# Query/key weights loaded in halves ahead of x's second chunk, the first attention scores one pooling tile later, x's third chunk loaded two tiles later

**Profiler page.** How to read it: one execution, slowest core, us unless ns; L and a number is a source line. 1 busy time by engine, 2 the same in 40 slices (tenths; PEclk the granted TensorE clock), 3 DMA queues, 4 the chain that set the end, 5 groups by cost and what they waited for, 6 DMA issues and landing times.

```text
span 957.9 us, 16207 instructions; the slowest of 8 cores (953.3 to 957.9 us)
## 1 busy us (share of the span) xinstructions
PE 922.4 (96%) x4917; PEld 474.8 (50%) x5014; DVE 583.5 (61%) x1071; ACT 449.7 (47%) x831; POOL 205.6 (21%) x226
## 2 busy tenths in 40 slices
PE   3998999999999999999999999999999999999996
PEld 1454555666666654444444444444444444444443
DVE  6849756654433343665478878762866666664756
ACT  2274777677777742446435455650004455553000
POOL 5634745311121122555111111010000000000000
PEclk9999999999999999999999999999999999999999
DMA  9973100531412247574466763696426444540221
GB/s 143 178 136 56 38 21 25 95 62 37 77 35 50 48 121 138 144 175 113 128 127 142 166 127 75 163 196 107 154 78 157 78 86 67 89 66 1 99 100 66
DMA packets 31108, 94.91 MB, mean 99 GB/s; under 512 B 4896, under 2 KB 8352, under 8 KB 30256
## 3 DMA queue, kind: packets, MB, share of 16 engines
q0 software_dynamic: 12832, 52.70, 32.9%
q1 hardware_dynamic: 18192, 41.17, 13.2%
HBM read 125.11 MB, written 16.78 MB: 148 GB/s over the span
## 4 chain that ended last, share of the span: by engine, by line
PE 91%; DMA 3%; DVE 2%; issue 2%; ACT 1%; POOL 1%; DVEq 0%; ACTq 0%; POOLq 0%
PE ps L860 29%; PE ps L880 16%; PE ps L819 11%; PE ps L840 6%; PE ps L711 5%; PE ps L778 3%; PE ps L825 3%; PE ps L830 3%; PE ps L806 2%; PE ps L783 2%; PE ps L733 2%; PE ps L807 2%; PE ps L722 2%; DMA wqk<-wqk 2%; DMA wgu<-wgu 1%
## 5 line engine op out<-in xcount | busy, mean ns | idle before, releaser
L860 PE MATMUL ps<-x1T,wgu 128*128 128x512 bf16 x1378 | 308.8, 379 | 3.6 <-DMA wgu<-wgu 1.2
L860 PEld LDWEIGHTS ps<-x1T,wgu 128*128 128x128 bf16 x1408 | 137.4, 98 | 168.1 <-issue 3.6
L957 ACT ACTIVATE PT<-ps 128x512 bf16<-128x512 f32 (+1 forms) x288 | 153.7, 572 | 80.7 <-PE ps L783 55.5
L819 PE MATMUL ps<-xT,wm 128*128 128x512 bf16 x494 | 124.0, 379 | 1.0
L1002 ACT ACTIVATE abuf<-ps 128x512 f32<-128x512 f32 x88 | 52.6, 598 | 139.6 <-PE ps L860 134.4
L1215 DVE SCALAR_TENSOR_TENSOR cbuf<-abuf,small,cbuf 128x512 f32<-128x512 f32 x88 | 66.0, 750 | 84.8 <-ACT cbuf L1005 84.5
L1394 POOL DMA_DIRECT2D wgu<-wgu x44 | 23.7, 539 | 338.9 <-PE ps L860 338.9
L880 PE MATMUL ps<-wdb,hT 128*128 128x512 bf16 (+1 forms) x358 | 80.3, 372 | 0.4
L778 PE MATMUL ps<-q,k 72*128 72x256 bf16 x288 | 78.9, 274 | 1.1 <-ACT PT L957 0.8
L880 PE MATMUL ps<-wda,hT 128*128 128x512 bf16 (+1 forms) x354 | 79.4, 372 | 0.4
L1365 POOL TENSOR_TENSOR mix<-m,m 128x512 bf16<-128x512 f32 x32 | 41.4, 1293 | 175.9 <-DVE m L1156 175.9
(11 more groups left out here) (150 smaller groups left out, 1206.2 us busy)
## 6 DMA issues: line engine op xcount, KB each, us to landing
wgu<-wgu POOLq DMA_DIRECT2D x44, 512.0 KB, 5.9
wm<-wm POOLq DMA_DIRECT2D x16, 768.0 KB, 9.0
xres<-x SPq DMA_DIRECT2D x16, 512.0 KB, 6.7
x1s<-row SPq DMA_DIRECT2D x16, 512.0 KB, 3.3
row<-x1s SPq DMA_DIRECT2D x16, 512.0 KB, 4.5
out<-row SPq DMA_DIRECT2D x32, 256.0 KB, 2.0
wda<-wd POOLq DMA_DIRECT2D x5, 512.0 KB, 9.2
wdb<-wd POOLq DMA_DIRECT2D x3, 768.0 KB, 20.7
```

Source lines behind the costliest of these rows:

```text
L819: m = e.matmul(out[:, :], wm[w][:, 8 * q + dt, :], xc[c][:, dt, :], start=dt == 0, stop=dt == 7)
L860: m = e.matmul(out[:, :], wgu[n % 3][:, k, dt, :], x1T[half][:, dt, c * 512:(c + 1) * 512], start=dt == 0, stop=dt == 7)
L957: e.activation(out=PT[i % 6][:, 0:n], in_=ps[i % 2][:, 0:n], func=AF.Exp, scale=0.125).then_inc(exp_done, 1)
```

**Timings so far.**

| | before |
|---|---|
| time, median of 3 runs | 957.47 us (957.26 to 957.65) |
| the profiled execution's time | 959.49 us |
| its span, slowest core | 957.9 us |
| TensorE busy (PE) | 922.4 us, 96% |
| VectorE busy (DVE) | 583.5 us, 61% |
| TensorE's share of the chain that ended last | 91% |
| mean granted TensorE clock, cores 0 to 7 | 0.994 to 0.999 |

**Computes.**

```python
z = x @ w_in[l]
q = apply_rope(heads(z[..., :o0]), cos, sin)      # 8 heads of 64
k = apply_rope(heads(z[..., o0:o1]), cos, sin)
v = heads(z[..., o1:o2])
u_pool = z[..., o2:o3]
y_attn = moba_attention(q, k, v).transpose(0, 2, 1, 3).reshape(b, s, D_ATTN) @ w_branch_attn[l]
y_pool = multiscale_pool(u_pool, w_pool[l], pool_scale[l]) @ w_branch_pool[l]
mix = (g_attn * y_attn + g_pool * y_pool) @ w_out[l]
x = layer_norm(DEEPNORM_ALPHA * x + mix, ln1_g[l], ln1_b[l])
# then the gated MLP and the second layer_norm
```

**Patch.** The loads of weight tiles 1 and 2 are cut into two halves by hf, with a semaphore of their own for the second half, and stand ahead of x's second chunk in GpSimd's queue. TensorE's pairs come in a new order: (0,0), (0,1), (0,2), then (1,0) with (1,1), (1,2), (0,3), (1,3). VectorE's `halves` comes after the second pair and `spread` after the third. The first pooling tile stands alone ahead of the first scores, and x's third chunk is loaded behind it and the tile v(1, 0). SyncE's load of AM waits for the second half of weight tile 2.

```diff
     def proj():
         yield from rope_pairs(0, (0,))
+        yield from rope_pairs(0, (1,))
         put("halves")
-        yield from rope_pairs(0, (1,))
+        yield from rope_pairs(0, (2,))
         put("spread", 1)
         yield from rope_pairs(1, (0, 1))
-        for w in (2, 3):
-            yield from rope_pairs(0, (w,))
-            yield from rope_pairs(1, (w,))
+        yield from rope_pairs(1, (2,))
+        yield from rope_pairs(0, (3,))
+        yield from rope_pairs(1, (3,))
         put("ldrope", 2)
         for r in range(4):
             yield from v_tile(0, r)
         o.ring[:] = (2, 5, 6, 7)
+        yield from u_tile(0, 0)
+        past.add(("R", 0))
+        yield from v_tile(1, 0)
         put("ldx", 2)
-        past.add(("R", 0))
-        for g in range(4):
+        for g in range(1, 4):
             yield from u_tile(0, g)
             yield from v_tile(1, g)
         put("ldx", 3)
...
                 if d0 == 0:
-                    at.wait_ge(wqk_in[w], 16)
+                    if hf and w in (1, 2):
+                        at.wait_ge(wqkb_in[w - 1], 16)
+                    else:
+                        at.wait_ge(wqk_in[w], 16)
                     at.wait_ge(x_in[c], 16)
...
         e.dma_start(out=xc[0][:, 0:4, :], in_=xT_d[0][:, 0:4, :]).then_inc(x_in[0], 16)
+        e.dma_start(out=xc[0][:, 4:8, :], in_=xT_d[0][:, 4:8, :]).then_inc(xb_in[0], 16)
+        e.dma_start(out=wqk[1][:, 0, :, :], in_=wqk_d[1][:, 0, :, :]).then_inc(wqk_in[1], 16)
         rope_rows(0)
-        e.dma_start(out=xc[0][:, 4:8, :], in_=xT_d[0][:, 4:8, :]).then_inc(xb_in[0], 16)
+        e.dma_start(out=wqk[1][:, 1, :, :], in_=wqk_d[1][:, 1, :, :]).then_inc(wqkb_in[0], 16)
+        e.dma_start(out=wqk[2][:, 0, :, :], in_=wqk_d[2][:, 0, :, :]).then_inc(wqk_in[2], 16)
         e.dma_start(out=small[:], in_=small_d).then_inc(small_in, 16)
-        e.dma_start(out=wqk[1][:], in_=wqk_d[1]).then_inc(wqk_in[1], 16)
+        e.dma_start(out=wqk[2][:, 1, :, :], in_=wqk_d[2][:, 1, :, :]).then_inc(wqkb_in[1], 16)
+        e.dma_start(out=xc[1][:, 0:4, :], in_=xT_d[1][:, 0:4, :]).then_inc(x_in[1], 16)
         rope_rows(1)
-        e.dma_start(out=xc[1][:, 0:4, :], in_=xT_d[1][:, 0:4, :]).then_inc(x_in[1], 16)
         e.dma_start(out=xc[1][:, 4:8, :], in_=xT_d[1][:, 4:8, :]).then_inc(xb_in[1], 16)
-        e.dma_start(out=wqk[2][:], in_=wqk_d[2]).then_inc(wqk_in[2], 16)
         e.dma_start(out=wqk[3][:], in_=wqk_d[3]).then_inc(wqk_in[3], 16)
...
     def sync(e):
         at = Once(e)
-        at.wait_ge(wqk_in[1], 16)
+        at.wait_ge(wqkb_in[1], 16)
         e.dma_start(out=AM[:], in_=am_d).then_inc(am_in, 16)
```

More of the change, by code:

```diff
@@ L566, in sems @@
         return [sem(f"{name}{i}") for i in range(n)]
+    wqkb_in = sems("wqkb_in", 2)
     wqk_in, x_in, xb_in, rope_in, wm_in = sems("wqk_in", 4), sems("x_in", 4), sems("xb_in", 2), sems("rope_in", 4), sems("wm_in", 3)
```

**After the run.** Run time went up by 0.51%.

The changed kernel takes 962.76 us (median of 5 runs) against 957.47 us: 5.3 us more, ratio 1.0051 with a 95% interval of 1.0039 to 1.0062. It is slower, clear of noise. The medians here and in the experiments are over all executions of a kernel; the ratios leave out the few in which half of the cores or more ran at a lower granted clock and the time was 5 to 19% longer.

What follows compares the result with a forecast made beforehand. TensorE was taken to follow GpSimd's load queue until 20.4 us, then mostly its own work; query/key gained 1.5 us, later scores and load about zero, the rest kept it: 957.5 - 1.6 = 955.9 us, range 953.2 to 957.8.

Steps and rivals of the forecast that it cites:

- the step that was counted as zero: Attention behind query/key work: scores one tile later delay VectorE's normalisation about 1 us, pooling sums go ahead; about zero net.
- the gain of 1.5 us in the query/key stage: Start of the kernel: with the new load order, query/key work ends near 44.7 us, 1.5 us gained.
- The forecast's starting point: Query/key stage before the change: TensorE runs without a wait to 46.25 us, at granted clock 0.66 from 20 to 25.
- the slow stretch that the new order was to hide: TensorE at 20 to 25 us, clock 0.66: 14 matmuls take the time of about 22; would fall mostly into waits.
- the forecast start of 44.7 us: End of query/key work: 64 matmuls left at 31 us take 12.8 to 13.8 us, ending near 44.7.
- estimated at 31 us: GpSimd's load queue: the two halves of x's second chunk land near 27 and 31 us.
- the forecast rate: GpSimd's load queue: about 145 to 150 KB per us, used to estimate all landings in the new order.
- its two sources: Rate readings: x's second half and 128 KB of rotary rows in 4.36 us; 576 KB in the next 4.2.
- The count of 64 matmuls left then: Query/key stage: 48 first-chunk and 16 second-chunk matmuls done while waiting; 64 left at 31 us, taking 12.8 to 13.8 us.
- TensorE's work keeps what is gained or lost ahead of it: Rest of the span behind the attention: it is TensorE work and keeps the gain, 957.5 - 1.6 = 955.9 us.
- the later load of x's third chunk pays nothing: Load of x's third chunk, moved later: it has slack and pays nothing.
- The way to the other side that the prediction named: First chunk's last scores without projection tile: VectorE waits grow 3 us, with low clock; 959.5 us; slower given 0.10.

**Why the prediction was wrong.**

The forecast was 955.9 us, 1.6 us faster; the kernel takes 962.76 us against 957.47, 5.3 us slower, outside the range of 953.2 to 957.8.

The main cause is the step that was counted as zero. The prediction said that scores one tile later delay the normalisation by about 1 us but put the pooling sums ahead of it, which would balance. What the move put ahead was not the sums on GpSimd alone but also VectorE's subtraction that waits for them. VectorE works through its list in order, so it stood idle at the subtraction (1.44 us near 79 us, 4.92 us near 121 us) with masks and normalisations of the attention behind it, and TensorE waited 3.2 us and 1.6 us for those. With the scores moved alone, and loads and pairs as before, the kernel was 0.37% slower (961.86 us against 958.51); its time from the first v tile to the end was 913.9 us on the mean of the cores, against 910.1 before and 913.8 with the whole change. With the two subtractions of the widest window and their pooling matmuls one tile later, and the change otherwise whole, that time was 910.2 us, and the kernel took 959.38 us against 957.52: the 3.7 us came back, and the 0.16% that is left is as much as the new loads and pair order cost alone. Two things speak for the order of the list, and not for the idle time itself, as the cause: VectorE stood idle at all the subtractions for 20.7 us in the kernel before and for 21.4 in the changed one, a growth of only 0.7 us; and with the same two subtractions put one tile earlier in the kernel before, and nothing else changed, it took 967.06 us against 958.51. The Trainium skill, "PSUM — Partial Sum Buffer", section "Engine vs sequencer instructions", states that the queues of ScalarE, VectorE and GpSimd are strictly first in, first out; the trace agrees, with 4.92 us of idle VectorE at 121 us and a mask and a normalisation that start only behind the subtraction.

The second step that failed is the gain of 1.5 us in the query/key stage; by the profiles it is a loss of 0.5 us (the v stage, the first work behind the query/key pairs, starts at 45.0, 45.1 and 45.5 us on the mean of the cores in the three profiled kernels with the old loads, at 45.3 to 46.3 in the five with the new: 45.2 and 45.7 on the mean). The forecast's starting point, a v stage that starts at 46.25 us with a granted clock of 0.66 between 20 and 25 us, is that of the slowest core, and of no other: the other seven show 1.00 in that stretch, and the mean start was 45.0 us. The kernel before on core 0:

```profile
23.01 21.14 PE L711 MATMUL ps<-xT,wqk 128*128 128x512 bf16 x96 [0.32 <-DMA xT<-xT]
43.99 3.19 PE L722 MATMUL ps<-wv,xT 128*128 128x512 bf16 x14
```

There 96 matmuls ran without a wait from the landing of x's second chunk on, at full clock, so the slow stretch that the new order was to hide did not exist. Against the mean, the forecast start of 44.7 us was a gain of 0.3 us, not 1.5. The landings were late besides: the second half of x's second chunk was estimated at 31 us, and the seven cores that waited for it did so until 30.8 to 33.7 us, 32.0 on the mean. Most of that is the start: those seven cores began at 12.5 us on the mean, and the forecast counted from the 11.80 of one core. The 2880 KB that follow in the queue (three half chunks of x, four half weight tiles, the rotary rows of two chunks and `small`) then came at 148 KB per us, which is the forecast rate, although one of its two sources does not give it: 576 KB in the 4.24 us from 16.16 to 20.40 are 136 KB per us, not 145 to 150. The count of 64 matmuls left then, at 13.97 us, was right. The loads and the pair order alone cost 0.16% (960.41 against 958.51 us). In the profile of that run 0.9 us are lost ahead of the v stage and 0.9 us behind it, where TensorE waited 1.1 us on the mean for SyncE's transfers of the queries, against 0.2 before. SyncE's transfers into the layout of the scores start 4.6 us later there (38.3 us instead of 33.7 on the mean), which the prediction did not follow. In the whole change the later scores hide that wait, 0.6 us on one core and none on the others.

That TensorE's work keeps what is gained or lost ahead of it was right: the first gate and up projection matmul came 4.4 us later (463.7 against 459.3 on the mean), close to the 4.2 us of the mean span. That the later load of x's third chunk pays nothing was also right as far as the runs show.

The way to the other side that the prediction named, longer waits for VectorE near 80 us with a low clock, 959.5 us, had the place and the engine right, and a size 3 us too small. The reason it gave, scores without projection tiles beside them, was not the one: with the subtractions moved the same scores had the same tiles beside them, and the time came back.

**What to carry to other kernels.**

When one list orders several in-order engines, moving one strand against another changes the order on every engine that takes from both; write down, for each of them, which operation now stands ahead of which, and what the first one waits for. An operation that waits long for another engine belongs behind the short ones whose inputs are ready and whose results TensorE needs, and its consumer has to be moved with it. Before a gain is sized by the slowest core's rows, the same stretch is read on the other cores: a low clock may be that core's alone, as it was here.

**What the runs showed of the hardware.**

In these runs a low granted clock of TensorE went with a longer time only where TensorE set the pace. In the kernel before, three cores kept 1.00 from 70 to 100 us and took 908.6, 908.8 and 909.4 us from the first v tile to the end; the five that fell to 0.69 to 0.77 in their lowest stretch of 5 us took 910.4 to 911.6. All eight had the same wait ahead of it, 2.1 to 2.2 us; why the clock fell on five only is not shown. With only the scores moved, seven cores fell to between 0.50 (the lower of the two levels, 1.2 GHz) and 0.71 from 80 to 85 us, around a wait of 3.2 us that all eight had, and one, core 6, stayed at 1.00; the seven took 913.6 to 914.3 us and core 6 took 913.7. From 50 to 165 us core 6 waited 5.2 us in all for the normalisation ahead of its next head, the seven 3.7 to 4.1. Its windows:

```profile
80.00:85.00 5.00, 3.90 (x28) 2.23 (x29) 4.66 (x10) 3.09 (x7) 0.01 (x1) 1.00 0.51 107
85.00:90.00 5.00, 4.12 (x24) 2.12 (x23) 4.66 (x7) 1.09 (x3) 3.60 (x3) 1.00 0.05 13
```

VectorE is busy 4.66 of 5 us in both, much as on a core at the low clock (4.59 and 4.69 on core 2 of the changed kernel, at 0.70 and 0.62): there its list sets the pace, and a faster TensorE only waits longer. From the subtraction behind the first wait to the end of the fourth normalisation that follows (76.02 to 95.13 us on core 1, at 0.50 from 80 to 85 us, and 75.84 to 94.94 on core 6) VectorE took 19.1 us on both.
